# Branch merge of a hybrid attention layer: from fp32r pairs to scaled fp16 pairs

### Which function is being tuned?

```python
def branch_merge(x, oa, ob, gate_a, gate_b, subln_b, w_oa, w_ob, w_out):
    B, T, _ = x.shape
    ob = rms_norm(ob, subln_b) * (1.0 - LAMBDA_INIT)
    ya = oa.reshape(B, T, W_A) @ w_oa          # W_A = 512, D_MODEL = 1024
    yb = ob.reshape(B, T, W_B) @ w_ob          # W_B = 512
    m = jax.nn.sigmoid(gate_a) * ya + jax.nn.sigmoid(gate_b) * yb
    return x + m @ w_out
```

### Which lines change?

The halves of the attention outputs (`os_`) and of the merge weights (`w_f`, buffers that the up-projection uses later) become fp16. All outputs share one power of two (`o_scale`), from bounds that the values' scales and the norm's gain give. Each block of merge weights has a power of two of its own: DVE takes the absolute maximum of the raw weights (`merge_peak`), PE spreads it over the partitions by a small matmul with ones, DVE computes scale and inverse (`merge_scale`), ACT makes the scaled high half (`merge_high`) and DVE the low half (`merge_low`). The first two blocks are done in the last attention unit, the following six inside the merge. The inverse replaces the factor 0.5 behind the gates.

```diff
-MERGE_WEIGHTS_AT = (5, 6)
+MERGE_PEAKS_AT = (4, 5)
+MERGE_WEIGHTS_AT = (6, 7)
...
-    os_ = [sb3o(f"o_{'hl'[h]}", [P, KB, T], F32R) for h in range(2)]
+    os_ = [sb3o(f"o_{'hl'[h]}", [P, KB, 2 * T], F16)[:, :, 0:T] for h in range(2)]
...
# PE
-                    r = mm(out, wsp3[s][a][:, kb, :], os_[b][:, LOW_AT[kb] if b else kb, tok], k == 0 and x3 == 0,
+                    r = mm(out, w_f[s][a][:, kb, :], os_[b][:, LOW_AT[kb] if b else kb, tok], k == 0 and x3 == 0,
...
                     branch(s, x, tok, 1, begin and c == 0).then_inc(S["mg_f"], 1)
+                    if more and c == 1:
+                        pe.wait_ge(S["wa_d"], i * 2 + (MERGE_PEAKS + 3 + s))
+                        mm(psS[:, 1024 + s:1025 + s], ones_b[:], peak_w[:, 6 + s:7 + s], True, True).then_inc(S["wp_f"], 1)
...
# ACT
+        def merge_high(s, scales):
+            act.wait_ge(S["ws_d"], scales)
+            copy(w_f[s][0], wraw3[s][:], scale=mw_scale[:, s:s + 1]).then_inc(S["w3h"], 1)
...
-            copy(os_[0][:, k, :], o_raw[k]).then_inc(S["oh_d"], 1)
+            copy(os_[0][:, k, :], o_raw[k], scale=o_scale).then_inc(S["oh_d"], 1)
...
-                    copy(ms[0][:, i * 2 + s, c0:c0 + m], mt[x][0][:, 0:m], scale=0.5).then_inc(S["m_h"], 1)
-                w3_high(s, (i * 32 + 64) if (isinstance(i, int) and i < 3) or not isinstance(i, int) else 144,
-                        "mg_f", i * 6 + (3 * s + 3))
+                    copy(ms[0][:, i * 2 + s, c0:c0 + m], mt[x][0][:, 0:m], scale=mw_inv[:, s:s + 1]).then_inc(S["m_h"], 1)
+                if isinstance(i, int) and i == 3:
+                    w3_high(s, 144, "mg_f", 18 + 3 * s + 3)
+                else:
+                    act.wait_ge(S["mg_f"], i * 6 + (3 * s + 3))
+                    merge_high(s, i * 8 + (MERGE_SCALES + 8 + 4 * s))
...
# DVE
+        def merge_peak(s, loaded):
+
+            dve.wait_ge(S[f"w3_s{s}"], loaded)
+            dve.tensor_reduce(out=peak_w[:, 6 + s:7 + s], in_=wraw3[s][:].rearrange("p k c -> p (k c)"), axis=AX,
+                              op=ALU.max, apply_absolute_value=True).then_inc(S["wa_d"], 1)
+
+        def merge_scale(at, found, steps, bank):
+
+            top, scale, inverse = mw_top[:, at], mw_scale[:, at], mw_inv[:, at]
+            dve.wait_ge(S["wp_f"], found)
+            dve.tensor_scalar(top, bank, 2.0 ** -100, None, ALU.max).then_inc(S["ws_d"], 1)
+            dve.wait_ge(S["ws_d"], steps + 1)
+            dve.tensor_scalar(top.bitcast(I32), top.bitcast(I32), EXPONENT, None, ALU.bitwise_and).then_inc(S["ws_d"], 1)
+            dve.wait_ge(S["ws_d"], steps + 2)
+            dve.tensor_scalar(inverse.bitcast(I32), top.bitcast(I32), float(-14 * ONE_EXP), None, ALU.add)
+            dve.tensor_scalar(scale.bitcast(I32), top.bitcast(I32), -1.0, float(268 * ONE_EXP), ALU.mult, ALU.add
+                              ).then_inc(S["ws_d"], 1)
+            dve.wait_ge(S["ws_d"], steps + 3)
+            dve.tensor_scalar(inverse, inverse, o_half, None, ALU.mult).then_inc(S["ws_d"], 1)
+
+        def merge_low(s, number):
+            dve.wait_ge(S["w3h"], number)
+            scaled_rest(w_f[s][1], wraw3[s][:], mw_scale[:, s:s + 1], w_f[s][0]).then_inc(S["w3l"], 1)
...
                     dve.tensor_tensor(mt[x][0][:, 0:m], mt[x][0][:, 0:m], mt[x][1][:, 0:m], ALU.add).then_inc(S["mg_d"], 1)
                     dve.wait_ge(S["m_h"], j + 1)
-                    dve.scalar_tensor_tensor(ms[1][:, i * 2 + s, c0:c0 + m], mt[x][0][:, 0:m], 0.5,
+                    dve.scalar_tensor_tensor(ms[1][:, i * 2 + s, c0:c0 + m], mt[x][0][:, 0:m], mw_inv[:, s:s + 1],
                                              high_of(ms[0][:, i * 2 + s, c0:c0 + m]), ALU.mult, ALU.subtract
                                              ).then_inc(S["m_l"], 1)
-                w3_low(s, i * 2 + (s + 3))
+                    if more and c == 0:
+                        merge_peak(s, i * 32 + 64)
+                if more:
+                    merge_scale(slice(s, s + 1), i * 2 + (MERGE_SPREADS + 2 + s), i * 8 + (MERGE_SCALES + 4 + 4 * s),
+                                psS[:, 1024 + s:1025 + s])
+                    merge_low(s, i * 2 + (s + 3))
+                else:
+                    w3_low(s, i * 2 + (s + 3))
...
-        with dve.Fori(0, 4) as i:
-            merge(i)
+        with dve.Fori(0, 3) as i:
+            merge(i, True)
+        merge(3, False)
```

More of the change, by code:

```diff
@@ L71 @@
 BATCHES = {"late": (0, 2), "early": (2, 5)}
-MERGE_WEIGHTS_AT = (5, 6)
+MERGE_PEAKS_AT = (4, 5)
+MERGE_WEIGHTS_AT = (6, 7)
+MERGE_PEAKS, MERGE_SPREADS, MERGE_SCALES = 41, 17, 68
 LOW_AT = [3, 4, 5, 6, 7, 2, 1, 0]
@@ L155, in unit_plan @@
         jobs((n, 0))
+        if not nxt and n == MERGE_PEAKS_AT[1] + 1:
+            plan.append(("W3S",))
         if split_tail and kind == "A":
@@ L172, in unit_plan @@
         scores(n + 2, 1)
+        if not nxt and n in MERGE_PEAKS_AT:
+            plan.append(("W3A", MERGE_PEAKS_AT.index(n)))
+        if not nxt and n == MERGE_PEAKS_AT[1]:
+            plan.append(("W3P",))
         if not nxt and n in MERGE_WEIGHTS_AT:
@@ L298, in build @@
     last_inv = w_scl[:, 32:34]
+    o_top, o_scale, o_half = (w_scl[:, 24 + i:25 + i] for i in range(3))
+    mw_top, mw_scale, mw_inv = w_scl[:, 27:29], w_scl[:, 29:31], scl[:, 13:15]
     peak_w = sb("peak_w", [P, 8], BF16)
@@ L844, in job @@
                 pe.wait_ge(S["of_d"], U.u + 1)
+                if not U.nxt:
+                    pe.wait_ge(S["ws_d"], MERGE_SCALES + 4)
                 for j, t in enumerate(TGROUPS[c]):
@@ L922, in _ @@
                 pe.wait_ge(S["xe_d"], 4)
+                pe.wait_ge(S["lam_v"], 3)
+                mm(psT[:, 512:512 + P], sub_g.broadcast_to([P, P]), ident[:], True, True)
                 spread_weights(psT, 6, *BATCHES["late"])
@@ L984, in body @@
                     r.then_inc(S["t_f"], 1)
+                elif it[0] == "W3P":
+                    pe.wait_ge(S["pj_d"], U.j0 + U.job["G12"])
+                    pe.wait_ge(S["wa_d"], MERGE_PEAKS + 2)
+                    mm(banks[0][:, 0:2], ones_b[:], peak_w[:, 6:8], True, True).then_inc(S["wp_f"], 1)
                 elif it[0] == "WP" and it[1]:
@@ L1026, in branch, with merge @@
                     kb = 4 * g + k
-                    r = mm(out, wsp3[s][a][:, kb, :], os_[b][:, LOW_AT[kb] if b else kb, tok], k == 0 and x3 == 0,
+                    r = mm(out, w_f[s][a][:, kb, :], os_[b][:, LOW_AT[kb] if b else kb, tok], k == 0 and x3 == 0,
                            k == 3 and x3 == 2)
             return r
-        def merge(i):
+        def merge(i, more=True):
             for s in range(2):
@@ L1034, in merge @@
                 pe.wait_ge(S["w3l"], n3 + 1)
-                begin = isinstance(i, int) and s == 0
+                begin = isinstance(i, int) and i == 0 and s == 0
                 if begin:
@@ L1047, in merge @@
                     branch(s, x, tok, 1, begin and c == 0).then_inc(S["mg_f"], 1)
+                    if more and c == 1:
+                        pe.wait_ge(S["wa_d"], i * 2 + (MERGE_PEAKS + 3 + s))
+                        mm(psS[:, 1024 + s:1025 + s], ones_b[:], peak_w[:, 6 + s:7 + s], True, True).then_inc(S["wp_f"], 1)
         pe.wait_ge(S["o_d"], 108)
         merge(0)
-        with pe.Fori(1, 4) as i:
+        with pe.Fori(1, 3) as i:
             merge(i)
+        merge(3, False)
         pe.wait_ge(S["m_l"], 3 * KB - 3)
@@ L1478, in body @@
                 elif it[0] == "W3":
-                    w3_high(it[1], 32, "pj_f", U.j0 + U.job["G12"])
+                    act.wait_ge(S["pj_f"], U.j0 + U.job["G12"])
+                    merge_high(it[1], MERGE_SCALES + 4)
                 elif it[0] == "OS":
@@ L1678, in _ @@
         dve.memset(one_t, 1.0)
+        dve.memset(o_top, 2.0 ** -100)
         dve.memset(ones_b[:], 1.0).then_inc(S["onb"], 1)
@@ L1795, in split_qkv, with scale_of @@
                     rest(low, whole, high).then_inc(S["spl_d"], 1)
-        def scale_of(found, scale, inverse, n0, p_inverse):
+        def scale_of(found, scale, inverse, n0, p_inverse, to_a):
             top = scl[:, 1:2]
@@ L1804, in scale_of @@
                     lambda: dve.tensor_scalar(inverse.bitcast(I32), top.bitcast(I32), float(-14 * ONE_EXP), None, ALU.add))):
+                if n == 3 and to_a:
+                    dve.tensor_tensor(o_top, o_top, top, ALU.max)
                 step().then_inc(S["scd"], 1)
@@ L1819, in scale_v @@
             to_b = U is not None and U.next_kind == "B"
-            scale_of("vb_d", v_scale, v_inv, 0 if U is None else U.u * 8 + 8, p_inv_b if to_b else 1.0 / P_SCALE)
+            scale_of("vb_d", v_scale, v_inv, 0 if U is None else U.u * 8 + 8, p_inv_b if to_b else 1.0 / P_SCALE, not to_b)
         def cached_k_low(n, bank, c):
@@ L1864, in _ @@
             elif it[0] == "WS":
+                dve.wait_ge(S["wp_f"], 3)
+                link(dve.tensor_reduce(out=o_half, in_=psT[:, 512:512 + P], axis=AX, op=ALU.max, apply_absolute_value=True))
```

(19 more changed lines are left out.)

### Where does the old version spend its time?

One profiled execution on the slowest core, in us unless ns is written; L12 is line 12 of the kernel. 1 busy time (PEld: TensorE's weight loads), 2 busy tenths in 40 slices (PEclk: granted clock), 3 DMA queues, 4 the chain that ended last, 5 costly groups with the idle time before them and its releaser, 6 DMA issues.

```text
span 1864.8 us, 31161 instructions
## 1 busy us (share of the span) xinstructions
PE 1772.5 (95%) x12029; PEld 1310.5 (70%) x12029; DVE 1148.0 (62%) x2362; ACT 759.6 (41%) x1314; POOL 102.9 (6%) x174
## 2 busy tenths in 40 slices
PE   6989999999999999997999999999999999999999
PEld 4556666666656555555899976668976679866699
DVE  7465656656576757667656588774247762477731
ACT  5546455555556556556322243332013331133321
POOL 3110101010010000000000000000000000000011
PEclk9989999999999999998899999999999999999999
DMA  6350607042322304032342211111111111111122
GB/s 193 97 155 14 186 1 197 3 119 82 84 70 55 99 22 131 2 107 70 119 141 94 82 37 54 45 45 57 45 35 45 55 41 47 39 54 47 41 78 69
DMA packets 152074, 137.93 MB, mean 74 GB/s; under 512 B 7832, under 2 KB 134978, under 8 KB 151968
## 3 DMA queue, kind: packets, MB, share of 16 engines
q1 hardware_dynamic: 135328, 78.84, 15.6%
q0 software_dynamic: 16640, 57.63, 9.6%
HBM read 109.24 MB, written 27.21 MB: 73 GB/s over the span
## 4 chain that ended last, share of the span: by engine, by line
PE 81%; DVE 6%; ACT 6%; issue 4%; DMA 2%; POOL 0%; DVEq 0%; SPq 0%; ACTq 0%; POOLq 0%
PE bank L767 43%; PE psS L767 18%; PE psO L767 11%; PE psT L767 3%; PE psT L983 2%; DMA cum_s<-c_scr 2%; ACT sc L1438 1%; DVE sc L1948 1%; ACT pT_h L1202 1%; DVE peak_w L1689 1%; PE bank L795 1%; ACT k_tm L1202 0%; ACT w_h L1202 0%; DVE rstd L2188 0%; PE psT L979 0%
## 5 line engine op out<-in xcount | busy, mean ns | idle before, releaser
L767 PE MATMUL bank<-xn_hi,w_h 128*128 128x364 f16 (+1 forms) x984 | 316.4, 322 | 7.6 <-DVE xn_lo L1676 2.4
L767 PE MATMUL bank<-xn_lo,w_h 128*128 128x364 f16 (+1 forms) x984 | 315.5, 321 | 0.0
L767 PE MATMUL bank<-xn_hi,w_l 128*128 128x364 f16 (+1 forms) x984 | 315.3, 320 | 0.0
L767 PE MATMUL psS<-x_h,wf_l 128*128 128x364 f16 (+1 forms) x528 | 167.4, 317 | 0.0
L767 PE MATMUL psS<-x_h,wf_h 128*128 128x364 f16 (+1 forms) x528 | 167.4, 317 | 0.0
L767 PE MATMUL psS<-x_l,wf_h 128*128 128x364 f16 (+1 forms) x528 | 167.4, 317 | 0.0
L1578 ACT ACTIVATE ct<-u,vecs 128x1090 f32<-128x1090 f32 x44 | 57.1, 1297 | 264.8 <-DVE u L2212 234.8
L767 PEld LDWEIGHTS bank<-xn_hi,w_h 128*128 128x128 f16 x984 | 97.1, 99 | 71.1 <-issue 9.4
L767 PEld LDWEIGHTS bank<-xn_hi,w_l 128*128 128x128 f16 x984 | 97.2, 99 | 56.8 <-issue 1.8
L767 PEld LDWEIGHTS bank<-xn_lo,w_h 128*128 128x128 f16 x984 | 97.3, 99 | 49.6 <-issue 1.8
L1676 DVE SCALAR_TENSOR_TENSOR pT_l<-psT,pT_h 128x1024 f16<-128x1024 f32 (+8 forms) x72 | 54.4, 756 | 117.9 <-ACT pT_h L1202 117.7
(11 more groups left out here) (381 smaller groups left out, 4154.5 us busy)
## 6 DMA issues: line engine op xcount, KB each, us to landing
wraw<-in_w_up SPq DMA_DIRECT2D x44, 512.0 KB, 3.8
wraw<-in_w_in SPq DMA_DIRECT2D x41, 512.0 KB, 7.8
gate<-gate_scr POOLq DMA_DIRECT2D x16, 544.0 KB, 4.5
wraw<-in_w_down SPq DMA_DIRECT2D x16, 448.0 KB, 3.8
cum_s<-c_scr POOLq DMA_DIRECT2D x8, 544.0 KB, 8.4
x_scr<-xT POOLq DMA_DIRECT2D x8, 544.0 KB, 7.2
sqq<-rt_scr SPq DMA_DIRECT2D x16, 272.0 KB, 4.5
sqk<-rt_scr SPq DMA_DIRECT2D x16, 272.0 KB, 5.6
```

Source lines behind the costliest of these rows:

```text
L767: return pe.matmul(out, w, x, start=first, stop=last, **kw)
```

### How long did it take before?

| what | value |
|---|---|
| median of 3 runs | 1865.83 us |
| profiled execution | 1866.58 us, span 1864.8 us |
| mean granted TensorE clock | 0.987 |
| PE busy | 1772.5 us (95%) |
| DVE busy | 1148.0 us (62%) |
| ACT busy | 759.6 us (41%) |
| merge, first to last of its matmuls | about 893 to 991 us |

### What was predicted before the run?

Matmuls bound the merge before, but DVE's longer sequence and PE's wait would pace it: six blocks 11 us more, last two 2.5 back, about 8; with 2 ahead of the merge, 10 us more: 1875.5 us, range 1869 to 1881.

### Faster or slower?

The kernel now needs 1.3% more time.

The kernel became slower: 1888.03 us (median of 4 runs, 1887.33 to 1889.32) against 1864.44 us before in the same runs. The ratio is 1.0126 with a 95% interval of 1.0113 to 1.0138. The two profiled executions (1887.33 and 1866.58 us) are 20.8 us apart, less than the medians, since the profiled one of before took longer than each of the timed ones; the traces can account for those 20.8 us only.

A forecast was written before the change was run, and what follows sets the result against it.

The forecast's parts named there:

- Direction and the two waits: Merge: slower, chance 0.88; DVE idles about 1.3 us before its low half and 0.9 us for the third chunk.
- The rival for "faster": Merge: PE's lead covers DVE's surplus and the fp16 pace holds, about 1859 us; chance of faster 0.06.
- six blocks cost about 6 x 1.8 = 11 us more: Six merge blocks with scaling: each takes about 13.8 us in place of 12.0, about 11 us more together.
- A block at full clock: Merge block with scaling: DVE's sequence of 12.9 us and its idling for PE's third chunk, about 13.8 us.
- The stretch ahead of the merge: Last attention unit: two peaks of 1.2 us and the scale in a stretch paced by DVE and ACT, 2 us more.
- The last two blocks: End of the merge: two blocks without scaling run at PE's pace and give back 2.5 us.
- The gain of fp16: Merge matmuls: 149 ns each, 10.8 us a block; eight blocks save at most 9 to 10 us.
- The rival of 1870 us: Merge: only PE's wait for the peak is hidden, 1870 us likely; no chance of its own given.

### Why was the prediction wrong?

The main cause of the measured slowdown is where the scale's search stands in the merge. PE, which takes its work in order, waits ahead of the third chunk of a block for a peak that DVE finds only between the first and the second chunk, because the small matmul that spreads this peak over the partitions stands there. With that one matmul moved behind the third chunk the kernel took 1875.3 us in place of 1888.0, 12.7 us less; by the ratios to the kernel before (1.0126 and 1.0061) that is about 12 of the 23.5 us lost. Nearly all of the rest in the merge is DVE's own sequence: with ACT's high half of the weights no longer behind the scale as well the kernel took 1868.2 us, and without the search 1865.0 us, no longer than the kernel before (1865.3 us in the same runs).

- **Direction and the two waits: right.** The forecast was that DVE's chain of peak, scale, ACT's high half and low half would outlast PE's fp16 pace, and that PE's wait for the peak would close a loop with DVE. Both waits stand in the trace: DVE idles 1.1 to 2.8 us ahead of the third chunk and 1.2 us ahead of the low half. The rival for "faster", that PE's lead covers DVE's added work, did not come: PE stood 2.3 to 3.1 us for the peak in each of the six blocks.
- **The step that failed: "six blocks cost about 6 x 1.8 = 11 us more".** They cost 20.8 us more (91.0 against 70.2 us). Three things make the difference of about 10 us.
  - The sum had no term for PE's clock. After idling 2.3 to 3.1 us for the peak PE dropped to the 1.2 GHz level for some 11 matmuls in three of the six blocks (granted clock 0.89 over such a block), which made them 16 us long. With 16 matmuls that serve nothing put into the wait no block dropped, and the kernel took 5.8 us less, the six blocks 5.1 us less. This is the largest single miss.
  - A block at full clock took 14.2 to 14.4 us, not 13.8: about 3 us over six. A chunk of DVE was put at 2.85 us, while the row of before gives 2.91 (935.27 to 938.18), and with a scale from memory it is longer: m_h takes 0.60 us in place of 0.51 with a constant, m_l 0.60 in place of 0.54. So three chunks took 8.9 us in place of 8.5. The scale steps took 0.84 us (947.44 to 948.28) in place of 0.7, and the wait for the third chunk 1.1 in place of 0.9.
  - The first block took only 10.2 us before, since the products of two of its chunks for the first branch were done while PE waited for the last outputs; the sum took 12.0 for it, 1.8 us.
- **The stretch ahead of the merge: under-sized.** It was put at 2 us; from one and the same softmax step (DVE's pT_l of 128x512 in the last attention unit) to the first gate product it grew by 4.4 us (26.8 to 31.2). The two peaks were counted, but not that PE would stand 4.1 us for their spread ahead of the next tile's transposes. With the spread moved behind them the stretch took 29.1 us.
- **The last two blocks: nearly right.** They gave back 3.7 us (19.6 to 15.9), against 2.5 in the sum.
- **The gain of fp16: right, a little high.** With the search left out PE ran without a gap and the merge took 82.9 us against 89.8: 6.9 us, where "at most 9 to 10" was taken. The 134 matmuls read from a 20 us window of the up-projection hold two small ones of one column and two that began before the window; 130 are left, 0.154 us each. In the chain of waits after the change 12 of them take 1.85 us, the same 0.154 each, which makes 72 of them 11.1 us, as the block without scales took; the sum had 10.8.
- **The rival of 1870 us, with only PE's wait for the peak hidden: too low.** With the spread behind the third chunk it came to 1875.3 us. The clock has no part in that; the first block, the longer chunks and the stretch ahead of the merge do. That 1875.3 us is almost the forecast for the whole change is chance: it is another kernel.

The 0.154 us also let a rule be tested. The Trainium skill (TensorE: Matmul & The Clock Gate, section "Back-to-back issue gap") gives columns / 2.4 + 2.5 ns at the full clock for an isolated matmul, an estimate of 154 ns for 364 columns; the trace agrees. The same section of the Trainium skill says that in a stream of weight loads and matmuls this is too much at large column counts; here, with a weight load for each matmul (12038 of either), 364 columns took 154 ns all the same, and the measurement decides. Of a kernel whose groups of matmuls each wait for a DMA the Trainium skill says on the same page (section "HAM oscillation — how this bites in real kernels") that every group starts again at the lower level; the trace agrees that a wait can bring it, but here it came after three waits of six, and the matmuls first began 0.15 to 0.16 us apart and fell to 0.30 us only 0.8 to 1.3 us after the spread.

What stays open: without the search the merge gains 6.9 us and the stretch ahead of it loses 4.3, so some 2.6 us should be left over, while the measured ratio allows at most 2 us (0.9989). In the seven traces the softmax step ahead of the merge comes between 872.6 and 876.5 us, though no edit but the change itself touches what is before it; in the trace without the search it comes 2.2 us later than in that of before (876.5 against 874.3). That scatter may hide the rest, and it wasn't taken apart. Nor is it known why three of PE's six waits brought the lower clock and three did not, and it was not tried to keep the search and lose nothing by it.

### What carries over to other kernels?

On an engine that takes its work in order, as PE did here, a wait holds back everything behind it: put a small helper matmul behind the large ones that don't need it, as late as its reader allows. Before adding a search for a scale to a loop, sum the other engine's block (here DVE: three chunks, peak, scale steps, wait for the copy, low half) and compare it with the matmuls' new, shorter block, not with the old one. A gap that a new wait opens on PE can have a second price, the slower matmuls behind it (here 5.1 us over three gaps of 2.3 to 3.1 us); ask for the granted clock of a stretch whenever such gaps appear.

### What did the runs show of the hardware that was not expected?

- Adding 96 matmuls that serve nothing made the kernel 5.8 us faster, since PE kept the 2.4 GHz level (granted clock 1.00 in all six blocks).
- The length of the idle stretch did not tell which block would fall to 1.2 GHz: of PE's six waits for the peak (2.34, 2.94, 3.05, 3.08, 3.08 and 3.07 us) the first, third and sixth were followed by the lower clock. With PE's spread in the attention unit moved, the waits were as long (2.34 to 3.08 us), and it was the first, second and fifth.
- A scale from memory in place of a constant costs ACT 0.09 us on 128x364 (0.51 to 0.60) and DVE 0.06 us (0.54 to 0.60).
